# Token turns ahead of the weights' turns in a stick-breaking attention pipeline

### Which function is being tuned?

```python
def stick_breaking(q, k, v, q_off, logit_bias):
    ...
        z = jnp.einsum('bqhd,bshd->bhqs', qi, kf) * Dh ** -0.5 + bias
        mask = kpos[None, :] < pi[:, None]
        l1mb = jnp.where(mask, jax.nn.log_sigmoid(-z), 0.0)
        after = lax.cumsum(l1mb, axis=3, reverse=True) - l1mb
        A = jnp.where(mask, jnp.exp(jax.nn.log_sigmoid(z) + after), 0.0)
        return jnp.einsum('bhqs,bshd->bqhd', A, vf)
```

### What was edited?

On TensorE the turns of the new rows and of the keys, in their steps, now stand ahead of the weights' turn of the same step; in the step of the values, weighing comes first, then the values' turn, then the weights' turn. The token turns wait for the copy of step g - 3 in place of g - 2, and the weights' turn of these steps waits until the tokens are taken. On ScalarE, in these three steps, the tokens are taken ahead of the masks and of the turned weights.

```diff
         for g in range(LAST + 3):
             i, u = g // NU, g % NU
+            tokens = i < GT and u in (V_TURNED, NEW_TURNED, K_TURNED)
             if g < LAST:
                 kept(2 * g)
                 kept(2 * g + 1)
-                stopped(2 * g)
-                stopped(2 * g + 1)
+                if not tokens:
+                    stopped(2 * g)
+                    stopped(2 * g + 1)
             if g in chunk_of:
                 take(*chunk_of[g])
-            if 2 <= g < LAST + 2:
+            if 2 <= g < LAST + 2 and not tokens:
                 take_turned(2 * g - 4)
                 take_turned(2 * g - 3)
             if u == V_TURNED and i < GT:
...
+            if tokens:
+                stopped(2 * g)
+                stopped(2 * g + 1)
+                take_turned(2 * g - 4)
+                take_turned(2 * g - 3)
...
         def turn_weights(g):
             i, q, c = piece(g)
-            pe.wait_ge(tok_taken, 5 * i + (5 if g % NU + 2 > K_TURNED else 3 if g % NU + 2 > NEW_TURNED
-                                           else 2 if g % NU + 2 > V_TURNED else 0))
+            pe.wait_ge(tok_taken, 5 * i + (5 if g % NU + 2 >= K_TURNED else 3 if g % NU + 2 >= NEW_TURNED else 2))
...
             for q in range(2):
-                if g >= 2:
-                    pe.wait_ge(AT_ready, 2 * (g - 2) + q + 1)
+                if g >= 3:
+                    pe.wait_ge(AT_ready, 2 * (g - 3) + q + 1)
...
-            if 2 <= g < LAST + 2:
-                turn_weights(g - 2)
-            if g >= 3:
-                weigh(g - 3)
-            if i < GT and u == V_TURNED:
-                turn_tokens(vT, tile_of["V", i], 5 * i, g)
             if i < GT and u == NEW_TURNED:
                 pe.wait_ge(tok_taken, 5 * i + 2)
-                pe.wait_ge(AT_ready, 2 * (g - 2) + 1)
+                pe.wait_ge(AT_ready, 2 * (g - 3) + 1)
                 nc.tensor.transpose(TURN[0][0:NB, 0:P], kT[:, i % 2, T:NT], k.ident[:])
                 nc.tensor.transpose(TURN[0][0:NB, P:2 * P], vT[:, T:NT], k.ident[:]).then_inc(tok_turned, 1)
             if i < GT and u == K_TURNED:
                 turn_tokens(kT[:, i % 2, :], tile_of["K", i], 5 * i + 3, g)
+            if g >= 3 and u == V_TURNED:
+                weigh(g - 3)
+            if i < GT and u == V_TURNED:
+                turn_tokens(vT, tile_of["V", i], 5 * i, g)
+            if 2 <= g < LAST + 2:
+                turn_weights(g - 2)
+            if g >= 3 and u != V_TURNED:
+                weigh(g - 3)
```

### What did one profiled run look like?

How to read it: one execution, slowest core, us unless ns; L and a number is a source line. 1 busy time by engine, 2 the same in 40 slices (tenths; PEclk the granted TensorE clock), 3 DMA queues, 4 the chain that set the end, 5 groups by cost and what they waited for, 6 DMA issues and landing times.

```text
span 1342.4 us, 22563 instructions
## 1 busy us (share of the span) xinstructions
PE 1227.8 (91%) x7621; PEld 1027.2 (77%) x7621; DVE 832.4 (62%) x1096; ACT 472.1 (35%) x873; POOL 388.2 (29%) x261
## 2 busy tenths in 40 slices
PE   5896989989989986899999999799999998999997
PEld 5885757768768666799998998587888876568886
DVE  5758987999974544779798696343543344433221
ACT  6524535545545741132321324312222132322211
POOL 2476534433530015547664562000000000000000
PEclk9998989999999987899998999899999998999999
DMA  8776488587583446466555542856556654645220
GB/s 287 231 221 189 125 255 248 165 244 226 164 261 105 137 90 212 142 199 203 184 173 181 168 152 87 265 178 196 170 178 203 192 173 141 204 145 171 63 63 32
DMA packets 201029, 235.80 MB, mean 176 GB/s; under 512 B 13763, under 2 KB 122514, under 8 KB 200906
## 3 DMA queue, kind: packets, MB, share of 16 engines
q1 hardware_dynamic: 195282, 218.18, 53.1%
q0 software_dynamic: 5632, 16.18, 3.4%
HBM read 213.78 MB, written 20.63 MB: 175 GB/s over the span
## 4 chain that ended last, share of the span: by engine, by line
PE 52%; DVE 15%; issue 11%; SPq 10%; DMA 7%; ACT 4%; POOL 1%; DVEq 0%; POOLq 0%; ACTq 0%
PE bank L163 15%; PE bank L2665 13%; PE bank L417 7%; PE bank L2370 3%; SPq L2229 3%; SPq L2225 2%; DVE bp_page_z L2243 2%; DMA ring<-w_in 2%; SPq L2353 2%; SPq L2357 1%; PE bank L1120 1%; DVE w_lo L151 1%; PE bank L1153 1%; DVE cp_page_z L2243 1%; PE bank L1637 1%
## 5 line engine op out<-in xcount | busy, mean ns | idle before, releaser
L163 PE MATMUL bank<-xh,w_hi 128*128 128x344 f32 x864 | 290.3, 336 | 12.3 <-DVE w_lo L151 12.0
L163 PE MATMUL bank<-xh,w_lo 128*128 128x344 f32 x864 | 279.5, 323 | 0.0
L163 PE MATMUL bank<-xl,w_hi 128*128 128x344 f32 x864 | 279.4, 323 | 0.0
L2237 POOL TENSOR_TENSOR ring<-ring,cp_q 128x1024 f32<-128x1024 f32 x64 | 165.0, 2599 | 143.7 <-DMA ring<-cache_sb_k 143.5
L2237 POOL TENSOR_TENSOR bp_keys<-bp_keys,bp_q 128x1024 f32<-128x1024 f32 x64 | 169.1, 2661 | 117.7 <-DMA bp_keys<-cache_sb_k 117.5
L163 PEld LDWEIGHTS bank<-xh,w_hi 128*128 128x128 f32 x864 | 166.1, 192 | 43.3 <-issue 28.5
L163 PEld LDWEIGHTS bank<-xl,w_hi 128*128 128x128 f32 x864 | 165.8, 192 | 1.4 <-issue 1.2
L163 PEld LDWEIGHTS bank<-xh,w_lo 128*128 128x128 f32 x864 | 165.5, 192 | 0.0
L417 PE MATMUL bank<-xh,w_hi 128*128 128x344 f32 x408 | 135.0, 331 | 1.7 <-DVE w_lo L396 1.1
L417 PE MATMUL bank<-xh,w_lo 128*128 128x344 f32 x408 | 131.6, 323 | 0.0
L417 PE MATMUL bank<-xl,w_hi 128*128 128x344 f32 x408 | 131.4, 322 | 0.0
(11 more groups left out here) (368 smaller groups left out, 2035.3 us busy)
## 6 DMA issues: line engine op xcount, KB each, us to landing
ring<-cache_sb_k SPq DMA_DIRECT2D x128, 256.0 KB, 2.9
cp_values<-cache_sb_v SPq DMA_DIRECT2D x128, 256.0 KB, 3.1
bp_keys<-cache_sb_k SPq DMA_DIRECT2D x128, 256.0 KB, 3.1
dp_values<-cache_sb_v SPq DMA_DIRECT2D x128, 256.0 KB, 2.8
ring<-w_in SPq DMA_DIRECT2D x36, 512.0 KB, 5.9
o_raw<-w_out SPq DMA_DIRECT2D x8, 1024.0 KB, 5.7
c_w_raw<-w_in SPq DMA_DIRECT2D x15, 512.0 KB, 5.1
o_mix<-mix SPq DMA_DIRECT2D x7, 1024.0 KB, 6.7
```

Of the source, the lines that this page charges most:

```text
L163: last = self.nc.tensor.matmul(self.bank(j, c), w[:, j % 2, k, :], x[:, k, c * CH:(c + 1) * CH], start=(k == 0 and n == 0), stop=(k == KT ...
L2237: self.nc.gpsimd.tensor_tensor(self.keys[:, s], self.keys[:, s], q, ALU.mult).then_inc(self.scaled.sem, 1)
```

### What were the times without the change?

| | |
|---|---|
| time, median of 3 runs | 1342.79 us (1336.55 to 1345.03) |
| the profiled execution's own time | 1344.1 us |
| its span | 1342.4 us |
| TensorE (PE) busy | 1227.8 us, 91% |
| VectorE (DVE) busy | 832.4 us, 62% |
| ScalarE (ACT) busy | 472.1 us, 35% |
| GpSimd (POOL) busy | 388.2 us, 29% |
| mean granted TensorE clock | 0.961 |

### Did it help?

New time over old: 1.0066, so slower.

| | before | after |
|---|---|---|
| time, median of 20 runs each | 1340.45 us (1334.50 to 1346.16) | 1348.85 us (1340.92 to 1359.11) |
| ratio to before, 95% interval | | 1.0066 [1.0045, 1.0088] |
| the profiled execution's own time | 1344.1 us | 1351.56 us |
| its span, mean granted clock | 1342.4 us, 0.961 | 1349.8 us, 0.955 |

A forecast was written before the change was run, and what follows sets the result against it. The prediction took TensorE to bound the stage that the change touches. Three values' steps cost 4 us, of which a microsecond may be hidden: 1342.8 + 3, so 1346 us, with 1336 to 1353 us as the range.

The forecast's parts named there:

- 12 us of waits at the token turns: TensorE's waits for ScalarE at the token turns of four tiles: at most 12 us, 0.9%, could be won.
- A wait of about 0.8 us for the copies in each token step: At the weights' turns, TensorE waits until ScalarE has taken the tokens: about 0.8 us in each of twelve steps.
- A second wait of about 1.2 us in the values' step: In the values' step, scores wait for masks, which wait for the turned weights, with nothing covering them: about 1.2 us.
- 1.4 us lost for each values' step: Balance of the values' step: 0.6 us of idle goes, about 0.8 + 1.2 us comes, some 1.4 us worse.
- One tile's loss hidden by other waits: Of the four tiles' values' steps, one tile's loss is hidden, so three steps cost 4 us.
- A microsecond hidden in TensorE's 9.7 us of waits for the paged values: Of the 4 us lost in values' steps, a microsecond may vanish in TensorE's 9.7 us of waiting for values.
- The steps of the new rows and of the keys balance at nothing: In these two token steps weighing still covers a part of the waits; gain and loss were put at nothing.
- The slower rival: Both waits open in all twelve token steps, about 1.7 us each, some 20 us: 1363 us; slower by over 1%: 0.05.
- The sum, +3 us: Whole kernel: 1342.8 + 3, so 1346 us, no change by 1%; chance of within 1%: 0.90.

### Why was the prediction right, and what it left out?

The main cause of the 8.4 us: in the step that turns the values, weighing and the token turns moved ahead of the weights' turn. TensorE then waits 0.80 us for ScalarE to copy the tokens and 1.03 us for the masks, with nothing left to cover either; each such step of tiles 1 to 3 grew from 8.8 to 10.3 us. With that one step changed and the other two left alone, the kernel took 1351.05 us, 1.007 of before [1.0039, 1.0101], as much as with the whole change (1.0066 [1.0045, 1.0088]). The gaps cost a second time by TensorE's granted clock, which fell behind them in some of the tiles; with the gaps filled by useless turns, which nobody reads, it didn't fall in any of the nine token steps (three in each of tiles 1 to 3).

- **That 12 us of waits at the token turns bound what could be won, and would not be won** (right). All 12 us went: the token turns have no wait in the trace after. But 9.1 us came back at the weights' turns and 6.7 us at the scores.
- **A wait of about 0.8 us for the copies in each token step** (right: in tiles 1 to 3 0.80 us for the values, 0.64 us for the new rows, 0.80 to 1.24 us for the keys; a little less in tile 0).
- **A second wait of about 1.2 us in the values' step, because the masks wait for the turned weights and nothing covers them** (right, 1.03 us). With the sums of the page scores, which were in the step anyway, put in that place, the step fell from 10.3 to 9.4 us and the kernel to 1343.45 us.
- **1.4 us lost for each values' step** (right: 1.47 to 1.48 us).
- **One tile's loss hidden by other waits** (the number was right, 0.23 us lost in tile 0, but by luck). Nothing hides it: tile 0 has nothing to weigh yet in that step, so TensorE waited 1.64 us for the turned weights already before, and waits 0.74 and 1.03 us after.
- **A microsecond hidden in TensorE's 9.7 us of waits for the paged values** (not seen: that wait was 11.1 us after, in the profiled pair).
- **The steps of the new rows and of the keys balance at nothing** (nearly right: 0.1 us and 0.1 to 0.4 us worse, where the clock holds). Changed alone they gave 1342.17 us, 1.0017 [0.9994, 1.004].
- **The slower rival, both waits open in all twelve steps at 1.7 us each** (didn't come, and its price doesn't follow: the two waits it names, 0.8 and 1.2 us, make 2.0 us, and the 12 us of old waits that go weren't taken off).
- **The sum, +3 us** (the way was right, the size was not: +8.4 us). The step that failed is the sum, which priced each gap by its own length. The term it lacks is the clock. In the profiled execution four token steps ran partly at 1.2 GHz, and took 1.58, 1.56, 1.10 and 1.54 us longer than the same steps of the kernel whose gaps were filled with useless turns: 5.8 us. In that kernel the values' steps are as long, 10.29 to 10.31 us, the clock falls in none of the nine steps, and the whole took 1343.92 us, 1.0035 [1.0005, 1.0064].

The timed runs bear this out. Let one minus the mean granted clock, times the span, stand for the time that the clock cost a run: an estimate from the runs' own clocks, and at most that, since it takes TensorE as the limit everywhere. It averages 51.5 us before, 56.1 us after the change and 48.1 us with the gaps filled. So of the 9.2 us between the means of these runs before and after, at most some 4.7 us are the clock; the rest, some 4.5 us, fits three values' steps at 1.48 us each. The clocks of single runs scatter by more than the difference (0.957 to 0.967 before, 0.949 to 0.968 after), so this split is rough. That 1348.85 us still lies in the stated range of 1336 to 1353 us is owed to the 7 us that the range left above the sum, and to no term for the clock.

The Trainium skill, "TensorE: Matmul & The Clock Gate", section "A second HAM failure mode: psum-queue depth-cycling", says that short idles between groups of matmuls can make the clock swing between its two levels; this trace agrees in tiles 1 and 2, with 0.57 and 0.56 behind gaps of 0.80 and 1.03 us, and shows no fall behind the same gaps in tile 3.

The profiled pair adds up as follows. The nine token steps of tiles 1 to 3 sum to 76.30 us before and 87.68 us after, 11.4 us more: 4.4 us of gaps in the values' steps, 5.8 us of the clock, 1.2 us in the other steps. Tile 0 was 1.6 us shorter, and the other steps of tiles 1 to 3 4.7 us. One of these shows how: TensorE's longest wait there for VectorE's products with the gates, 4.0 us in tile 1 before, was 1.5 us after. So the stage, from the first scores to the last, grew from 384.3 to 389.4 us. Another 2.9 us of the pair's 7.5 us lie ahead of the stage, where both programs are the same.

What stays open: which gap makes the clock fall. Gaps of 0.80 and 1.03 us were followed by a fall in tiles 1 and 2 and not in tile 3, and with the values' step alone changed in tile 2 only. Two of the four falls in the changed kernel's token steps stand behind the shorter gaps of the new rows' step; yet with the new rows and the keys alone changed the kernel took 1342.17 us, which can't be told from the kernel before. How much of the loss the later waits hide in other executions isn't known either. Not tried was more room for the masks: they wait for the weights' turn because they write to the four buffers that it empties.

### What carries over to other kernels?

A hand-over between two engines through one buffer isn't saved by turning the order round: ask what covers the wait on the other side, and keep independent work for the place where the engine would wait. The step lengths of a timeline, from one step's first instruction to the next, show such a loss to a tenth of a microsecond where the times spread by 10 us and more. Price a gap of a busy TensorE by its length and by the granted clock of the stretch behind it; here a pair of gaps of 0.6 to 1.0 us each could cost another 1.1 to 1.6 us.

### What did the runs show of the hardware?

- Work that nobody needs, put into TensorE's gaps, shortened the next step: 7.96 us against 9.54 us in tile 1, with the granted clock at 1.00 and not 0.57 over the 3.4 us behind the gaps. The scores' four matmuls took 1.13 us in the one and 1.70 us in the other.
- The gaps ahead of such a fall of the clock were short: 0.80 and 1.03 us in a stretch of 11.2 us in which TensorE was busy for 9.59 us, and 0.64 and 0.77 us ahead of four others, in three kernels. In other tiles the same gaps were followed by none.
- A single gap of 1.48 us was followed by no fall in tiles 1 to 3 of the kernel before. With the values' step alone changed it stood ahead of one, in tile 3, a step behind the gaps of 0.80 and 1.03 us.
